# A two-block transformer without TensorE's unread products between its stages

**Trace summary.** One profiled execution on the slowest core, in us unless ns is written; L12 is line 12 of the kernel. 1 busy time (PEld: TensorE's weight loads), 2 busy tenths in 40 slices (PEclk: granted clock), 3 DMA queues, 4 the chain that ended last, 5 costly groups with the idle time before them and its releaser, 6 DMA issues. The chain is left out here.

```text
span 2482.7 us, 33149 instructions
## 1 busy us (share of the span) xinstructions
PE 2326.2 (94%) x13436; PEld 2028.7 (82%) x13437; DVE 1776.1 (72%) x2221; ACT 1333.1 (54%) x1457; POOL 0.2 (0%) x5
## 2 busy tenths in 40 slices
PE   5979999988999999999999999898799999979998
PEld 5868999977888888888888888687599988759997
DVE  2345556775898989898989899645488863548885
ACT  3343334544776777777777777535443343544333
POOL 0000000000000000000000000000000000000000
PEclk9989999998999999999999999889799999979999
DMA  5323554323999989898989899534045442414551
GB/s 189 147 94 114 186 188 156 122 85 145 344 366 338 379 330 380 329 379 329 378 332 378 332 373 364 228 129 153 32 164 191 174 171 95 153 39 161 187 183 73
DMA packets 78816, 551.80 MB, mean 222 GB/s; under 512 B 9834, under 2 KB 10632, under 8 KB 12484
## 3 DMA queue, kind: packets, MB, share of 16 engines
q1 hardware_dynamic: 76062, 541.32, 58.1%
q10 hardware_dynamic: 2598, 8.30, 1.0%
HBM read 548.54 MB, written 1.05 MB: 221 GB/s over the span
## 5 line engine op out<-in xcount | busy, mean ns | idle before, releaser
L131 DVE TENSOR_TENSOR weights_low<-weight_ring,weights_high 128x2048 fp32r<-128x2048 f32 x500 | 1143.2, 2290 | 312.1 <-ACT weights_high L121 301.3
L121 ACT CAST weights_high<-weight_ring 128x2048 fp32r<-128x2048 f32 x500 | 953.3, 1908 | 141.2 <-PE banks L149 128.3
L147 PE MATMUL banks<-weights_high,hidden_columns_high 128*128 128x512 f32 (+1 forms) x1560 | 574.8, 368 | 16.4 <-DVE hidden_columns L452 4.3
L149 PE MATMUL banks<-weights_high,hidden_columns_low 128*128 128x512 f32 (+1 forms) x1560 | 560.1, 359 | 0.0
L148 PE MATMUL banks<-weights_low,hidden_columns_high 128*128 128x512 f32 (+1 forms) x1560 | 559.4, 359 | 0.0
L147 PE MATMUL banks<-hidden_columns_high,weights_high 128*128 128x256 f32 x1280 | 365.8, 286 | 10.5 <-DVE statistics L564 8.6
L148 PE MATMUL banks<-hidden_columns_low,weights_high 128*128 128x256 f32 x1280 | 364.7, 285 | 0.0
L149 PE MATMUL banks<-hidden_columns_high,weights_low 128*128 128x256 f32 x1280 | 364.7, 285 | 0.0
L147 PEld LDWEIGHTS banks<-weights_high,hidden_columns_high 128*128 128x128 f32 x1560 | 305.9, 196 | 58.0 <-issue 11.0
L149 PEld LDWEIGHTS banks<-weights_high,hidden_columns_low 128*128 128x128 f32 x1560 | 304.8, 195 | 40.8
L148 PEld LDWEIGHTS banks<-weights_low,hidden_columns_high 128*128 128x128 f32 x1560 | 305.9, 196 | 36.0
(11 more groups left out here) (386 smaller groups left out, 1944.6 us busy)
## 6 DMA issues: line engine op xcount, KB each, us to landing
weight_ring<-in_moe_ff SPq DMA_DIRECT2D x336, 1024.0 KB, 5.5
weight_ring<-in_conv_ff SPq DMA_DIRECT2D x66, 1024.0 KB, 4.9
weight_ring<-in_dense_ff SPq DMA_DIRECT2D x33, 1024.0 KB, 4.8
weight_ring<-in_w_in SPq DMA_DIRECT2D x18, 1024.0 KB, 4.8
weight_ring<-in_b_w_in SPq DMA_DIRECT2D x13, 1024.0 KB, 4.8
weight_ring<-in_a_w_in SPq DMA_DIRECT2D x10, 1024.0 KB, 6.7
weight_ring<-in_cmp_w SPq DMA_DIRECT2D x8, 1024.0 KB, 4.8
weight_ring<-in_w_o SPq DMA_DIRECT2D x8, 1024.0 KB, 6.6
```

The costliest lines, as they stand in the source:

```text
L121: act.copy(self.high[:, s % PARTS, :], self.raw[:, c % RAWS, :]).then_inc(self.high_made.sem, self.high_made.one())
L131: vec.tensor_tensor(self.low[:, s % PARTS, :], self.raw[:, c % RAWS, :], f32(self.high[:, s % PARTS, :]), ALU.subtract).then_inc(self.low_ ...
L147: pe.matmul(to, lh, rh, start=first, stop=False)
L149: return pe.matmul(to, ll, rh, start=False, stop=last)
```

**Starting point.**

- median of 3 runs: 2479.73 us (2478.67 to 2482.89)
- the profiled execution: 2484.02 us, span 2482.7 us
- PE busy: 2326.2 us, 94%
- DVE busy: 1776.1 us, 72%
- ACT busy: 1333.1 us, 54%
- mean granted TensorE clock: 0.961
- DMA: 551.80 MB, mean 222 GB/s

**Computes.**

```python
def rms_norm(x, g):
    xf = x.astype(F32)
    y = xf * lax.rsqrt(jnp.mean(xf * xf, axis=-1, keepdims=True) + EPS)
    return (y * g.astype(F32)).astype(x.dtype)

def first_block(x, mem, ...):
    x = x + diff_attention_mixer(rms_norm(x, ...), mem, ...)
    x = x + dense_swiglu(rms_norm(x, ...), ...)
    x = x + hgrn2_mixer(rms_norm(x, ...), mem, ...)
    x = x + moe_swiglu(rms_norm(x, ...), ...)       # 8 experts, 2 of them for each row
    return rms_norm(x, final_norm)

def second_block(x, p, ...):                        # h starts as x; two layers
    for i in range(DEPTH):
        a = rms_norm_2(h, pre_mix_g[i])
        ...                                         # sparse attention and spatial gating, both from a
        h = h + rms_norm_2(mix, post_mix_g[i])
        f = conv_ffn(rms_norm_2(h, pre_ffn_g[i]), w_up[i], conv_w[i], conv_b[i], w_down[i])
        h = h + rms_norm_2(f, post_ffn_g[i])
        gate = jax.nn.sigmoid(rms_norm_2(h, ple_norm_g[i]) @ w_ple_gate[i])
        h = h + gate * (p[i] @ w_ple_proj[i])
    return h
```

**Patch.** The unread products are no longer made, neither ahead of the transposes nor behind them. No wait and no other instruction is changed.

```diff
-    def keep_busy(n, count, ops):
-
-        for _ in range(count):
-            pe.matmul(bank(n), ops[:, 0, 0:P], ops[:, 0:2, :], start=True, stop=True)
...
         def tensor():
             if meanwhile is not None:
                 meanwhile()
-            if busy:
-                keep_busy(*busy)
             banks_free()
...
                 last.then_inc(turned.sem, turned.one())
-            if busy and busy[2] is AH:
-                keep_busy(0, 9, AH)
...
-        norm_columns(GAINS[:, 2, :], b_in, busy=(4, 18, AH), tail=2)
+        norm_columns(GAINS[:, 2, :], b_in, tail=2)
...
-        norm_columns(g_moe, moe_w, parts=False, rows=True, busy=(2, 16, AH), tail=2)
+        norm_columns(g_moe, moe_w, parts=False, rows=True, tail=2)
...
-        norm_columns(g_pre, first, (columns_in,), full=True, busy=(4, 24, AH), issue=load_layer, tail=0 if layer else 1,
+        norm_columns(g_pre, first, (columns_in,), full=True, issue=load_layer, tail=0 if layer else 1,
                      early=layer == 0)
...
-        norm_columns(g_ffn, conv_w[layer], busy=(0, 30, AH), issue=load_late, tail=1)
+        norm_columns(g_ffn, conv_w[layer], issue=load_late, tail=1)
...
-    norm_columns(GAINS[:, 4, :], dense_w, busy=(0, 16, HH), tail=2)
+    norm_columns(GAINS[:, 4, :], dense_w, tail=2)
```

More of the change, by code:

```diff
@@ L370, in program, with norm_columns @@
     DIAG = GC[:, 0, :].rearrange("p (t n) -> p t n", t=TT)
-    def keep_busy(n, count, ops):
-        for _ in range(count):
-            pe.matmul(bank(n), ops[:, 0, 0:P], ops[:, 0:2, :], start=True, stop=True)
-    def norm_columns(gain, first, loaded=(), parts=True, full=False, rows=False, meanwhile=None, busy=None, scratch=None,
+    def norm_columns(gain, first, loaded=(), parts=True, full=False, rows=False, meanwhile=None, scratch=None,
                      issue=None, tail=0, early=False):
```

**After the run.** The kernel now needs 0.65% more time.

The kernel without the unread products takes 2496.46 us (median of 5 runs, 2492.16 to 2500.53). Beside it the kernel before takes 2480.23 us (5 runs). The ratio is 1.0065, 95% interval 1.005 to 1.008, so the change costs 16 us.

The account below looks back on a forecast made before the run. The path was taken to go through ScalarE and VectorE, with TensorE idle there but for the dropped products. The sum 8 x 1.7 + 1 - 2 = 12.6 us, taken as 10, gave 2490 us, 8 times in 10 between 2484 and 2497.

Parts of the forecast that it names:

- its sum: Over all places: 8 x 1.7 + 1 - 2 = 12.6 us lost, taken as 10 us.
- the products ahead of the transposes hold TensorE's clock: Ahead of the transposes: after 1.95 us of idling, the 32 transposes take 5.43 us against 3.81, 1.6 us lost.
- hid behind the columns' arithmetic: At the transposes: part of their slowness may hide behind the columns' arithmetic, so 12.6 us was taken as 10.
- The removed products were off the path: In the waits around the transposes: 212 products, about 48 us of TensorE time, nearly none on the path.
- The predicted saving of 2 us: 0.2 us per place without products behind the transposes, 0.5 us where products ahead overrun the diagonal; 2 us in all.
- the other way that the forecast had named: Behind the transposes: nine products delay ready work 2.1 us at six places, clock holds, about 2467 us; faster by over 0.2%: 0.04.
- the flat price of 1.7 us for each of eight gaps: Five new gaps ahead of the transposes and three behind them, each unfilled one costing about 1.7 us.
- The gaps behind the transposes: New gaps on the path at the recurrent and two convolution places, about 1.7 us each.
- The gaps ahead at the convolution places: Ahead of the transposes at the two convolution places: two of the five new gaps, about 1.7 us each.
- The second layer's mixer place, The dense place: Ahead of its transposes: one of the five new gaps on the path, about 1.7 us.
- The expert place: Said to run already with gaps on both sides of its transposes; 1 us together with the first mixer place.

**Why the prediction was right in direction and range, and where its sum was wrong.**

A place is one of the seven calls that made the products: dense, recurrent and expert in the first block, and a mixer and a convolution place in each of the second block's two layers. The embedding gate follows each convolution stage; its own call never had such products.

**The main cause is as predicted: the products ahead of the transposes hold TensorE's clock.** With the products ahead of the transposes kept and those behind them removed, the kernel takes 1.0002 of the time before (0.999 to 1.0013); with those ahead removed and those behind kept, 1.005 (1.0033 to 1.0067); with all removed, 1.0065 (1.005 to 1.008). At the convolution places the gap ahead is 7.36 us, the granted clock from the gap through the transposes is 0.53 at the first, and the 32 transposes take 6.59 and 6.65 us in place of 3.81. The high and low parts of the columns wait for them, and the stage waits for those parts: at the first convolution place its first product came 8.5 us after the start of the transposes in place of 5.7. So none of the 2.8 us hid behind the columns' arithmetic, where the forecast had rounded its sum down from 12.6 to 10 us for that.

**It is the work in the products, not their presence.** With all 212 products in place but 8 columns wide in place of 512, the kernel takes 1.0057 (1.0036 to 1.0078) and the transposes 6.58 us. The Trainium skill, "TensorE: Matmul & The Clock Gate", Part 1, says of the gate that "the default state is throttled, and activity releases the throttle". The thin products show that having instructions to run did not keep it released here: at the first convolution place the clock was at 1.00 for the first 3.1 us of them and at 0.50 from there on, before the last had ended. The same part of the Trainium skill also says that the gate's ratio takes two values only, half and full; the traces agree, as every entry of their clock records is 0.50 or 1.00, and the 0.53 above is the mean of a stretch nearly all at half.

**The removed products were off the path, as predicted.** 212 products went, TensorE is busy 34 us less, and no stage began earlier by it in the trace. The predicted saving of 2 us wasn't seen either, and the other way that the forecast had named, in which the products behind the transposes hold up ready work and the time falls to 2467 us, is out: without them alone the ratio was 1.0002.

**The step that failed is the flat price of 1.7 us for each of eight gaps.** It was mis-sized in both directions:

- *The gaps behind the transposes (three, 5.1 us in the sum) cost nothing that can be measured.* Removing the products behind the transposes at all six places changed the time by 0.02% (-0.1% to 0.13%). The evidence was that an unfilled gap of 1.89 us was followed by a drop, and a filled one not. But the filled gap had only passed its drop to the next unfilled one: with the products the drop came at the embedding gate (clock 0.79), without them in the convolution's first products (0.66) and not at the gate (1.00). One gap was counted without asking what the next one would then do.
- *The gaps ahead at the convolution places cost more than 1.7 us.* The price was read from transposes that ran partly at half clock (5.43 us). After 7.36 us of idling nearly all 32 did, and the first products lost again: in the traces each place delays the stage by 4.3 us, and about 2.8 us are left when the drop at the embedding gate stays away. (The forecast had 3.4 us for such a place, half of it for the gap behind.) The second layer's mixer place, also priced at 1.7, lost 3.0 us in this trace.
- *The dense place costs nothing in the trace.* It has a drop in either kernel; the products ahead only moved it from the transposes into the first real products. The shift between the traces was -0.6 us ahead of the place, 0.9 us at the first real product and -0.6 us again some 8 us later. In all five traces in which its wide products are missing the shift behind it is that ahead of it within 0.1 us.
- *The expert place was misread.* The forecast took it to run with gaps on both sides already and gave it 1 us together with the first layer's mixer place. Before, 0.22 us stood ahead of its transposes and they took 3.81 us; after, 3.85 us stand there and they take 6.74. The work behind them began 2.9 us later, but 2.4 of the delay were gone 60 us on, so what this place costs stays open.
- *The first block as a whole* costs about 4 us: without its products alone the ratio was 1.0017 (1.0005 to 1.0029). Without the second block's products alone it was 1.0057 (1.0036 to 1.0077).

These errors partly cancelled, so 2490 us was forecast and 2496.46 measured, just inside the range of 2484 to 2497. Over the median before, 10 us were forecast and 16 came. The direction follows from the mechanism; that the sum came this near is in part luck.

**What no term held:** stages with no changed instruction also changed. In the profiled pair the attention stretch of the first layer, between the mixer's projections and the convolution place, took 2.5 us longer, and that of the second layer about 1 us. In the trace with products in the whole second block the first layer's attention stretch took 2.6 us longer too, though its place had its products; in the trace with all products ahead it took the same time as before. With products at three places only, that place had none, and the stretch took as long as before too. So this does not follow from the products of its place. The clock goes with it: of the eight traces on record, the stretch took 175.6 to 175.8 us with a granted clock of 0.87 to 0.90 in three (the kernel before among them), and 178.1 to 178.5 us with 0.85 or 0.86 in the other five. That it depends on when the stage begins is a guess; no run shows what sets it. The Trainium skill, "TensorE: Matmul & The Clock Gate", Part 1, says that the same kernel sees a different number of slow matmuls from run to run, by the gate's phase at its start. The five runs here fit that without proving it: they spread from 2492 to 2500 us, and the fastest has the highest mean clock, 0.954 beside 0.950 to 0.951. Which share of the 16 us each place holds therefore stays open below some us: products ahead at only the two convolution places and the second layer's mixer place left 1.0041 (1.0026 to 1.0055).

**What to carry to other kernels.**

A wait of some us on TensorE may cost again behind its end, when the next matmuls run at half clock and other engines wait for them; unread products of 512 columns in the wait can then pay, and as many of 8 columns didn't here. Price a gap by what stands behind it and not by its length alone, and follow the clock to the next gap before counting a drop as saved. One pair of traces isn't enough to share out a loss of 0.5% among places: take the place away alone and time it.

**What was not expected of the hardware.**

- A drop of the clock doesn't belong to one gap. Between the kernel before and the one without the products behind the transposes, filling the gap at 1815 us moved the drop by about 200 us, to the next gap, at the same cost (about 1.5 us).
- The granted clock can drop behind a wait of 1.89 us (0.66 in the 5 us that begin there) and stay at 1.00 behind an equal wait (the dense place after). At both, transposes just before had run at half clock, and neither that nor the wait's length told which.
- The clock fell while TensorE was still at work: in the kernel with thin products it read 1.00 for 3.1 us and then 0.50, with TensorE busy by its records on both sides (3.10 of 3.10 us, then 0.46 of 0.50).
- At the dense place, moving the drop from the real products into the transposes cost no time (the shift is -0.63 us ahead of it and -0.55 behind).
